# Input projection chunks by seven block products instead of eight, in two more places of a two-layer diffusion backbone

## The diff under test

Chunks CF_B and CQ and the queries' chunk AQ of both layers, and CF_F of the second layer too, are computed by the seven products as the last five are: seven chunks in all. For the chunks by feature each product is done in two parts of 128 features, with a 128x128 block of weights (or of a sum of weights) stationary and 128 tokens moving: 56 matmuls of 128 columns in place of 32 of 256. AQ has 28 of 256 columns in place of 16 of 512. The sums of the activations' blocks are made once more, in the buffer `spare`, at the end of quarter 1. VectorE's wait for ScalarE in the first decay round is moved one quarter later.

```diff
-FAST = list(range(13, N_IN))
-N_PLAIN = N_IN - len(FAST)
-A_SUMS_AT = 4 * FAST[0] - 3
+LATE = list(range(13, N_IN))
+EARLY = [[2, 3, AQ], [1, 2, 3, AQ]]
+FAST = [early + LATE for early in EARLY]
+PLAIN = [[c for c in range(N_IN) if c not in chunks] for chunks in FAST]
+EARLY_A_AT, EARLY_B_AT = 1, [5, 1]
+EARLY_CHAIN = {1: 0, 2: 1, 3: 4, AQ: 1}
+assert all(c in BY_FEATURE + (AQ,) for early in EARLY for c in early)
+A_SUMS_AT = 4 * LATE[0] - 3
...
+        early_a_sum = dict(zip(("S1", "S2", "S3", "S4"), (spare[:, i, :].rearrange("p (k t) -> p k t", k=4) for i in range(4))))
...
+        query_b_sum = {f"T{i + 1}": ch[:, i // 2, c:c + 2, :].rearrange("p c n -> p (c n)").rearrange("p (k n) -> p k n", k=4)
+                       for i, c in enumerate((BQ, BV, BQ, BV))}
...
+            if c not in LATE:
+                return EARLY_CHAIN[c] if p in ON_CHAIN else EX if p in ON_4 else EX + 1
             return PJ + (c + 1) % 2 if p in ON_CHAIN else 4 if p in ON_4 else 5
...
-                    first, before = c == FAST[0], max(c - 1, FAST[0])
+                    early = c not in LATE
+                    first = c == (EARLY[l] if early else LATE)[0]
+                    before = c if first else c - 1
                     if p == "A11 B11":
                         slot(l, "in", l, c)
-                        pe.wait_ge(proj_read, proj(l, c - 1, 0) if first else proj(l, max(c - 2, FAST[0] - 1), 1))
-                    if p == "A12 B21" and not first:
-                        pe.wait_ge(product_read, evacuated(l, before, "C12"))
+                        if early:
+                            pe.wait_ge(proj_read, proj(l, c - 2, 1) if c > 1 else proj(l, 0, 0))
+                        else:
+                            pe.wait_ge(proj_read, proj(l, c - 1, 0) if first else proj(l, max(c - 2, LATE[0] - 1), 1))
+                    if p == "A12 B21":
+                        if not first:
+                            pe.wait_ge(product_read, evacuated(l, before, "C12"))
+                        elif early:
+                            pe.wait_ge(proj_read, proj(l, c - 1, 0))
                     if p == "S2 T2":
-                        pe.wait_ge(a_summed, l + 1)
+                        pe.wait_ge(a_summed, 2 * l + (1 if early else 2))
                         pe.wait_ge(b_summed, summed(l, c, "T2"))
                         pe.wait_ge(product_read, evacuated(l, c, "C11 first"))
                     if p == "S1 T1":
-                        if first:
+                        if first and not early:
                             pe.wait_ge(rows_added, added(*MODS_AFTER[l][max(m for m in MODS_AFTER[l] if m < c)]))
-                        else:
+                        elif not first:
                             pe.wait_ge(product_read, evacuated(l, before, "C12 second"))
                     if p == "S3 T3":
                         pe.wait_ge(b_summed, summed(l, c, "T3"))
@@ -1310,9 +1334,16 @@
                         pe.wait_ge(product_read, evacuated(l, c, "C22"))
                     a, b = p.split()
                     on_top = p in ON_CHAIN[1:]
-                    for k in range(4):
-                        mm = pe.matmul(psum[:, product_bank(c, p), 0:HALF], a_block(a)[:, k, :], b_block(l, c, b)[:, k, :],
-                                       start=(k == 0 and not on_top), stop=(k == 3), skip_group_check=on_top)
+                    by_feature = c in BY_FEATURE
+                    for part in range(2 if by_feature else 1):
+                        for k in range(4):
+                            w = b_block(l, c, b)[:, k, :]
+                            if by_feature:
+                                mm = pe.matmul(psum[:, product_bank(c, p), part * P:(part + 1) * P], w[:, part * P:(part + 1) * P],
+                                               a_block(a, early_a_sum)[:, k, :], start=(k == 0 and part == 0 and not on_top), stop=(k == 3), skip_group_check=True)
+                            else:
+                                mm = pe.matmul(psum[:, product_bank(c, p), 0:HALF], a_block(a, early_a_sum if early else a_sum)[:, k, :], w,
+                                               start=(k == 0 and not on_top), stop=(k == 3), skip_group_check=on_top)
...
-                        dve.wait_ge(t_act, l * NT + (n + 1))
-                        dve.sem_inc(t_dve, 1)
+                        if g:
+                            decay_done(n)
...
-                    out = lambda i, j: ch[:, i - 1, GATE_BUF[c - 12], (j - 1) * HALF:j * HALF]
+                    early = c not in LATE
+                    out = lambda i, j: ch[:, i - 1, c if early else GATE_BUF[c - 12], (j - 1) * HALF:j * HALF]
+                    by_tile = lambda v: v.rearrange("p (f t) -> p f t", f=2) if c in BY_FEATURE else v
                     done = lambda p: dve.wait_ge(product_filled, filled(l, c, p))
                     own = lambda p: dve.wait_ge(product_read, evacuated(l, c, p))
                     p_ = lambda p: psum[:, product_bank(c, p), 0:HALF]
-                    bias = [bias_ring[:, c % RING, j * HALF:(j + 1) * HALF] for j in range(2)]
+                    bias = [bias_ring[:, c % RING, 2 * j:2 * j + 2].unsqueeze(2).to_broadcast([P, 2, P]) if c in BY_FEATURE
+                            else bias_ring[:, c % RING, j * HALF:(j + 1) * HALF] for j in range(2)]
                     if part == 0:
                         dve.wait_ge(bias_loaded[c % RING], l * (N_IN // RING * 16) + (c // RING + 1) * 16)
                         done("A11 B11")
-                        tt(out(1, 1), p_("A11 B11"), bias[0], ALU.add).then_inc(product_read, 1)
-                        tt(b_sum["T3"], block("B22"), block("B12"), ALU.subtract).then_inc(b_summed, 1)
...
-                        if c < FAST[-1]:
+                        if c + 1 in FAST[l]:
                             first_sums(c + 1)
                         done("A22 T4")
-                        tt(out(2, 1), p_("A22 T4"), bias[0], ALU.add).then_inc(proj_read, 1)
+                        tt(by_tile(out(2, 1)), by_tile(p_("A22 T4")), bias[0], ALU.add).then_inc(proj_read, 1)
...
+                    if q == T_AT[FIRST_DECAY] + 1:
+                        decay_done(FIRST_DECAY)
+                    if q == EARLY_A_AT:
+                        dve.wait_ge(xt_read, l * 4 + 2)
+                        dve.wait_ge(xt_read_act, l * 4 + 2)
+                        if l == 0:
+                            dve.wait_ge(xt_first, 1)
+                        a_sums(early_a_sum)
+                    if q == EARLY_B_AT[l]:
+                        first_sums(EARLY[l][0])
                     if q == A_SUMS_AT:
-                        a_sums()
-                    if q == 4 * FAST[0] - 1:
-                        first_sums(FAST[0])
+                        dve.wait_ge(h_dve, l * NH + NH)
+                        a_sums(a_sum)
+                    if q == 4 * LATE[0] - 1:
```

More of the change, by code:

```diff
@@ L218 @@
 assert A_SUMS_AT > max(H_AT)
+FIRST_DECAY = T_ROUNDS.index(("decay", 0, 0))
+assert T_AT[FIRST_DECAY] + 1 < T_AT[FIRST_DECAY + 1]
 assert HEAD_AT <= min(H_AT[H_ROUNDS.index(("out", 1, 0))], *(T_AT[T_ROUNDS.index(r)] for r in (("inter", 1, 0), ("na_cache", 1, 0), ("na_scores", 1, 0))))
@@ L593, in fast, with plain @@
         def fast(l, c):
-            return l * len(FAST) + FAST.index(c)
+            return sum(len(chunks) for chunks in FAST[:l]) + FAST[l].index(c)
+        def plain(l, c):
+            return sum(len(chunks) for chunks in PLAIN[:l]) + PLAIN[l].index(c) + 1
         def filled(l, c, p):
@@ L656, in product_bank, with a_block @@
         def product_bank(c, p):
+            if c not in LATE:
+                return EARLY_CHAIN[c] if p in ON_CHAIN else EX if p in ON_4 else EX + 1
             return PJ + (c + 1) % 2 if p in ON_CHAIN else 4 if p in ON_4 else 5
-        def a_block(name):
-            if name in a_sum:
-                return a_sum[name]
+        def a_block(name, sums=a_sum):
+            if name in sums:
+                return sums[name]
             i, j = int(name[1]) - 1, int(name[2]) - 1
@@ L669, in b_block @@
             if name in b_sum:
-                return b_sum[name]
+                return query_b_sum[name] if c == AQ else b_sum[name]
             i, j = int(name[1]) - 1, int(name[2]) - 1
@@ L684, in sigmoid_at @@
             n = (q - 4 * 12) // 2
-            if 12 + n // 2 < FAST[0]:
+            if 12 + n // 2 < LATE[0]:
                 return [(12 + n // 2, n % 2)]
-            return [(12 + m // 2, m % 2) for m in ([n - 1] if n % 2 else ([n - 1] if 12 + (n - 1) // 2 >= FAST[0] else []))]
+            return [(12 + m // 2, m % 2) for m in ([n - 1] if n % 2 else ([n - 1] if 12 + (n - 1) // 2 >= LATE[0] else []))]
         def added(l, m):
@@ L908, in _ @@
                     if (kind, c) == ("branch", 2):
-                        sp.wait_ge(product_filled, filled(l, FAST[-1], "A22 T4"))
+                        sp.wait_ge(product_filled, filled(l, LATE[-1], "A22 T4"))
```

(47 more changed lines are left out.)

## What the kernel has to compute

```python
(aq, ak, av, ao, ai_f, af_f, ai_b, af_b, bq, bk, bv,
 cf_f, cf_b, cq, ci, cg, ga, gb, gc) = jnp.split(h @ w_in_l + b_in_l, idx, axis=-1)
q = split_heads(aq, MA_HEADS)          # the matrix memory's queries
...
f_f = lb_l[0] + (1.0 - lb_l[0]) * jax.nn.sigmoid(cf_f.astype(f32))
f_b = lb_l[1] + (1.0 - lb_l[1]) * jax.nn.sigmoid(cf_b.astype(f32))
hq = split_heads(jax.nn.silu(cq.astype(f32)), HG_HEADS)
hi = split_heads(ci.astype(f32), HG_HEADS)
of, Sf = hgrn2_chunkwise(hq, 1.0 - f_f, hi, jnp.log(f_f), hS0[:, 0])
```

## Baseline

| | |
|---|---|
| time, median of 3 runs | 1294.35 us (1291.53 to 1294.54) |
| the profiled execution | 1290.71 us, span 1288.9 us |
| PE (TensorE matmul) busy | 1245.5 us, 97% of the span |
| PEld (weight loads, beside PE) busy | 772.0 us, 60% |
| DVE (VectorE) busy | 686.1 us, 53% |
| ACT, POOL busy | 274.4 us, 173.5 us |
| chain of waits that ended last | PE 85%, DMA 6%, DVE 6%, issue 2% |
| plain chunks, tokens on partitions (L1369) | 512 records, 228.7 us busy, TensorE idle before them 1.2 us |
| plain chunks, features on partitions (L1363) | 608 records, 136.7 us busy, idle before them 0.0 us |
| the add out of PSUM of 128x512 float32 on DVE (L2396, L2400) | 0.69 us each |

### One profiled run, no edit

The page is one execution under the profiler, slowest core; times in us unless marked ns, Lnnn a source line. Parts: engine busy times, 40 slices in busy tenths (PEclk is TensorE's granted clock), DMA queues, the critical chain, the costliest instruction groups (busy, mean ns, idle before and its releaser), DMA issues.

```text
span 1288.9 us, 19126 instructions
## 1 busy us (share of the span) xinstructions
PE 1245.5 (97%) x7454; PEld 772.0 (60%) x7454; DVE 686.1 (53%) x1276; ACT 274.4 (21%) x591; POOL 173.5 (13%) x127
## 2 busy tenths in 40 slices
PE   6999999999999999999999999999999999999995
PEld 2675577467744656555537656965884465565552
DVE  1234454567694755454452344555769556454545
ACT  0021121224321212111120212213432122111111
POOL 0002432022260000000000034311136000000000
PEclk9999999999999999999999999999999999999998
DMA  9954653566689699999996534244438959999994
GB/s 377 352 204 170 268 207 149 216 239 255 231 349 407 245 424 412 429 429 429 428 372 242 220 139 131 116 155 155 148 138 353 392 204 398 377 430 426 430 428 177
DMA packets 48440, 375.37 MB, mean 291 GB/s; under 512 B 15432, under 2 KB 19672, under 8 KB 24568
## 3 DMA queue, kind: packets, MB, share of 16 engines
q1 hardware_dynamic: 39840, 371.14, 71.7%
q10 hardware_dynamic: 8536, 3.35, 1.0%
HBM read 370.07 MB, written 4.40 MB: 291 GB/s over the span
## 4 chain that ended last, share of the span: by engine, by line
PE 85%; DMA 6%; DVE 6%; issue 2%; ACT 1%; SPq 0%; ACTq 0%; DVEq 0%
PE psum L1369 17%; PE psum L1549 14%; PE psum L1363 9%; PE psum L1314 9%; PE psum L1606 7%; DMA ch<-in_stream 5%; PE psum L1411 4%; PE psum L1057 2%; PE psum L1512 2%; PE psum L1557 2%; PE psum L1122 2%; PE psum L1425 2%; PE psum L1443 2%; PE psum L1040 2%; DMA tbuf<-in_stream 1%
## 5 line engine op out<-in xcount | busy, mean ns | idle before, releaser
L1369 PE MATMUL psum<-ring,hT 128*128 128x512 f32 x512 | 228.7, 594 | 1.2 <-DVE hT L2094 0.8
L1369 PEld LDWEIGHTS psum<-ring,hT 128*128 128x128 f32 x512 | 93.5, 190 | 103.4 <-issue 101.1
L1363 PE MATMUL psum<-hT,ring 128*128 128x256 f32 x608 | 136.7, 380 | 0.0
L1363 PEld LDWEIGHTS psum<-hT,ring 128*128 128x128 f32 x608 | 113.7, 190 | 17.8 <-issue 3.5
L1549 PE MATMUL psum<-ch,tbuf 128*64 128x256 f32 x1024 | 116.4, 381 | 0.7 <-DMA ch<-in_stream 0.7
L1549 PEld LDWEIGHTS psum<-ch,tbuf 128*64 128x64 f32 x1024 | 72.1, 137 | 47.7 <-issue 12.7
L1549 PE MATMUL psum<-ring,tbuf 128*64 128x256 f32 x832 | 94.9, 381 | 0.2 <-DMA ring<-in_stream 0.2
L1549 PEld LDWEIGHTS psum<-ring,tbuf 128*64 128x64 f32 x832 | 58.4, 137 | 29.9 <-DMA ring<-in_stream 0.4
L2848 POOL TENSOR_SCALAR ldata<-ldata 128x512 f32<-128x512 f32 x20 | 43.6, 2179 | 197.1 <-ACT ldata L1875 197.1
L2661 DVE TENSOR_SCALAR tbuf<-tbuf 128x256 f32<-128x256 f32 x32 | 9.4, 293 | 109.8 <-ACT tbuf L1971 109.8
L1606 PE MATMUL psum<-ring,tbuf 128*64 128x512 f32 x256 | 57.7, 593 | 1.8 <-ACT tbuf L1976 1.8
(11 more groups left out here) (392 smaller groups left out, 1868.2 us busy)
## 6 DMA issues: line engine op xcount, KB each, us to landing
ring<-in_stream SPq DMA_DIRECT2D x98, 2048.0 KB, 10.7
ch<-in_stream SPq DMA_DIRECT2D x50, 2048.0 KB, 17.9
bias_ring<-in_b_in SPq DMA_DIRECT2D x26, 256.0 KB, 7.9
tbuf<-in_stream SPq DMA_DIRECT2D x3, 2048.0 KB, 12.1
ring<-in_stream SPq DMA_DIRECT2D x6, 1024.0 KB, 19.7
hbuf<-in_stream SPq DMA_DIRECT2D x6, 1024.0 KB, 8.8
ldata<-in_ldata SPq DMA_DIRECT2D x2, 2048.0 KB, 13.6
ldata<-in_stream SPq DMA_DIRECT2D x2, 2048.0 KB, 15.1
```

Of the source, the lines that this page charges most:

```text
L1363: mm = pe.matmul(psum[:, b, part * G * P:(part + 1) * G * P], w[:, k, (2 * g + part) * P:(2 * g + part + 1) * P], hT[:, k, :], start=(k == ...
L1369: mm = pe.matmul(bank(PJ + g), hT[:, k, g * P:(g + 1) * P], w[:, k, :], start=(k == 0), stop=(k == KT - 1))
```

## Measured

New time over old: 1.0032, so close to no change.

Over 12 runs of each, the kernel with the change takes 1295.94 us (1291.82 to 1299.33), the kernel before 1291.66 us (1290.67 to 1294.54). The ratio is 1.0032 with a 95% interval of 1.0022 to 1.0042: slower by 4.3 us. The profiled execution after has a span of 1293.4 us, against 1288.9 us before.

What follows compares the result with a forecast made beforehand. TensorE was taken to bound the kernel where the change acts. Chunks by feature -7.5 us, AQ twice +4 to +6 us and small waits 1 us gave about -1.5 us: 1292.5 us, range 1285 to 1298.5.

Steps and rivals of the forecast that it cites:

- the term for AQ: Queries' chunk AQ: loses 2 to 3 us per layer in place of 1.8 us gain; +4 to +6 us for both.
- both waits: In AQ: TensorE waits 1 to 1.5 us before the first addition; the 5.7 us silu round delays its last product's bank.
- TensorE sets the time there: Where the change acts: TensorE bounds the kernel, idle only 1.2 us in all before the plain chunks.
- products with 128 moving columns nearly keep their pace: Chunks by feature: records of 128 columns take 0.111 us each, against 0.218 us for 256 columns.
- The gain of the chunks by feature: Five chunks by feature: each becomes 112 records, 12.4 us, saving 1.5 us; 7.5 us in all.
- the old pace: CQ before the change: 13.98 / 64 = 0.218 us per record of 256 columns.
- The mechanism in AQ: AQ: early TensorE wait of 1 to 1.5 us, then silu round before the bank-freeing addition; last product ends at 16 to 17 us.
- Slower by over 0.3%: Whole kernel: the outcome of a time over 0.3% slower than before, chance 0.16.
- the strongest way there: Five chunks by feature: VectorE falls behind there too, 1.5 to 2 us of wait in each, giving 1301 us.
- The early wait: AQ's start: CQ's last addition follows two sums, then exponential and 0.95 us on VectorE; TensorE waits 1 to 1.5 us.

## Looking back

### Why the prediction of a small gain was wrong

The measured outcome is +4.3 us (1.0032, interval 1.0022 to 1.0042), the forecast was -1.5 us. The main cause: in the queries' chunk AQ VectorE runs the recurrence's silu round, 5.7 us, in front of the addition that frees a PSUM bank for the chunk's last product, and TensorE stands idle for 3.35 us, in either layer. That is shown. With the silu round two quarters later, and all else of the change kept, the gap is gone and the time is 0.9975 of before; with AQ computed plainly and only the chunks by feature changed it is 0.9966 (0.9954 to 0.9978), a gain of 4.9 us.

The step of the forecast that failed is the term for AQ. The forecast saw both waits and put their net loss at 4 to 6 us for the two layers; in the trace AQ and the round behind it cost 9.8 us (6.2 and 3.6). Of these, 2.9 us are TensorE at its lower clock behind the gap, a term that the forecast did not have.

- That TensorE sets the time there and that products with 128 moving columns nearly keep their pace was right: the second layer's CQ chunk took 732.02 - 719.52 = 12.50 us for 112 records, 0.112 us each, against 0.111 forecast. The Trainium skill says, in "TensorE: Matmul & The Clock Gate", Part 2, that the next weights are loaded while a matmul runs. The trace agrees: 128x128 weights for every 128 columns slowed this pace by 3% only, 0.112 us against half of the 0.216 us of 256 columns.
- The gain of the chunks by feature was put at 1.5 us each, 7.5 us in all; the traces show 1.2 to 1.3 in four of them and 0.3 in the fifth, 5.3 us. For CQ the old pace was taken as the length of the block over its records, 13.98 / 64; that length includes the end of the last matmul, which overlaps what follows, and from start to start the chunk took 13.8 to 13.9 us. The new CF_B and CQ took 12.5 to 12.8 us from start to start, in place of 12.4. The 0.3 is CF_F of the second layer, behind which a small round of the matrix memory waited 0.73 us for VectorE, and before the change did not.
- The mechanism in AQ was forecast and came out: a wait of 1 to 1.5 us near its start (1.18 and 1.38 measured) and the silu round in front of the last product (3.35 us). The size was too small. AQ was to end 16 to 17 us after its start, a loss of 2 to 3 us; in the second layer, at full clock, it took 17.3, since 4.7 us of waits stand against 1.1 us that the seven products save, a loss of 3.6 us. Without the clock the term for the two layers was 1 to 3 us too small.
- One term was missing. After the gap the granted clock was 0.50, the level of 1.2 GHz, in the first layer of the profiled execution, and the last product took 3.58 us in place of 1.84; the rounds behind it took another 1.2 us more. This made AQ and the round behind it cost 6.2 us in that layer. With three float32 matmuls whose result nobody reads put into the gap, the clock stayed at 1.00 and the kernel took 1.0009 of before in place of 1.0032, 3.0 us less; that all of this comes from AQ is not shown. The Trainium skill says, in "TensorE: Matmul & The Clock Gate", Part 1, that an idle TensorE falls back to 1.2 GHz and that work brings 2.4 GHz; the trace agrees with its 0.50 behind the gap, and also shows the same gap of 3.35 us in the second layer with 1.00 behind it.
- The sum by these sizes: -5.3 us for the chunks by feature, +6.2 and +3.6 us for AQ, gives +4.5 us, the difference of the two spans (1293.4 - 1288.9). That it fits to the tenth is luck: a block of unchanged work at the start of the experts was 1.6 us longer in the first layer and 1.6 us shorter in the second than before, again by the clock.
- Slower by over 0.3% was given a chance of 0.16, and the strongest way there was named as VectorE falling behind in the chunks by feature, 1.5 to 2 us in each. That is not what happened: they kept their gain. The slower side was reached through AQ, which the forecast had in its sum but with too small a size and without the clock.
- The forecast time of 1292.5 us lies below the 1294.35 us of the three runs known then; twelve runs give 1291.66 us before, and with them the forecast would be above the kernel before. So the forecast and the measured 1295.94 us look closer than they are: the change was off by 5.8 us and in sign.
- The early wait was put down to CQ's last addition coming behind two block sums and to the exponential behind it, and the trace bears this out: VectorE stands idle for 1.69 us until the exponential is done, in both layers, and TensorE's waits of 1.18 and 1.38 us are shorter than that. With CQ plain and its addition in front of the two sums the wait was still 0.85 and 1.09 us, but there the sums (1.22 us each) start after AQ has begun. So putting the addition first only exchanges one wait for another; an order with the addition between the two sums was not run.

What stays open: AQ alone with seven products took 1301.6 us, more than its trace of a quicker execution (1298.2 us) accounts for; and how often the clock falls in either layer was not counted, since one execution of each kernel was traced. Only the mean granted clock of every execution is known.

### What to carry to other kernels

Seven products in place of eight save one eighth of TensorE's time only where the engine that adds the results has no long round of other work between them. Lay that engine's program beside the chunk in order: in front of each addition that frees a bank, sum the work that stands there, and compare it with the products that TensorE still may run. Where TensorE falls idle for some microseconds, ask for the clock behind the gap as well, and take a chunk's length from start to start, not from the busy length of its block. Before two traces are subtracted, compare a block that the change does not touch.

### What the runs showed of the hardware that was not expected

- The fall of the clock is not settled by the gap alone. Two gaps of 3.35 us in one execution, with the same products in front (behind a first wait of 1.18 and of 1.38 us), were followed by a granted clock of 0.50 (105.03 to 108.60 us) and of 1.00 (747.50 to 749.30 us). With 0.77 us of idle left after filler matmuls it was 1.00 in both layers.
- The gap had the same length, 3.35 us, in four places: both layers of the full change and both of the kernel with AQ alone. VectorE runs the same instructions in front of it each time.
- The clock also falls without such a gap. The block of 32 records at the start of the experts, whose TensorE work is the same in all, was traced twelve times, twice in each of the six kernels, behind waits of 0.9 us (first layer) and 1.4 us (second layer) and products of few columns: four times it took 3.81 to 3.84 us, and eight times 4.97 to 5.95 us; at 5.44 us the granted clock was 0.68, at 3.84 us 1.00.
- The clock between 20 and 30 us was 1.00 in the profiled executions before and after, but 0.82 and 0.70 in two of the experiments', where TensorE has the same work: AQ began at 90.44 and 91.73 us in them, against 89.74 us in the kernel with the full change. So 0.7 to 2 us of difference between executions come from the first stretch.
